# Second FFN of a decoder trunk: TensorE turns an inner pair's product behind both halves of the next pair

## The chip, the cores and the metric

The kernel runs on all 8 cores of one Trainium2 chip, four on each of its two dies. No core exchanges data with another: each works out 128 of the 1024 tokens, and each streams the whole set of weights for itself. The metric is the device time in microseconds (us) of the slowest core. A core has TensorE (PE, matrix products; PEld is its weight load), VectorE (DVE), ScalarE (ACT), GpSimd (POOL) and SyncE (SP, which issues the transfers), each with a program of its own, in strict order, tied to the others by semaphores.

## The reference

Two layers: sliding-window attention and an FFN, then a gated short convolution and an FFN, each behind an RMS norm and with a residual add. Only the second FFN matters here:

```python
def swiglu_ffn(h, w_gate_up, w_down):
    gate, up = jnp.split(h @ w_gate_up, 2, axis=-1)
    return (jax.nn.silu(gate) * up) @ w_down
...
        h = rms_norm(x, ffn_norm[i])
        x = x + swiglu_ffn(h, f_w_gate_up[i], f_w_down[i])
```

With d = 1024 and FF = 2816, a core has 128 tokens, float32 inputs and weights, and `w_gate_up` of 1024 x 5632.

## The kernel before

All weights come as 91 pieces of 128 x 2048 float32 (1 MiB each), in the order of use, into a ring of 12 slots `RAW`. SP issues the load of piece p once TensorE has used piece p - 12 (semaphore `w_used`).

In the second layer each float32 operand is split into a high and a low part, and each product is made of three matmuls (`PASSES`: high x high, high x low, low x high). ScalarE makes the high part of a piece (`split_hi`, line 689, `W_HI<-RAW`, a ring of 5) and VectorE the low part (`split_lo`, line 901, `W_LO<-RAW,W_HI`, in place over `RAW`). `split_hi` of piece p waits until TensorE has used piece p - 5; `split_lo` follows it, and TensorE waits for `split_lo` (semaphore `w_split`).

The second FFN works on 11 inner pairs q = 0..10 (`FF_PAIRS`), each 2 x 128 columns of the gate and the same of the up projection. A pair's weights are two pieces, one for each half of the inner dimension: `pair_half(p, q, h)` runs 12 matmuls (line 653) into PSUM bank q % 4. Then, for each pair:

1. ScalarE: silu of the gate half, `SG<-PS,NS`, once the pair's second half has ended.
2. VectorE: times the up half, `A<-PS,NS,SG` (line 1168), into one of two buffers `A32` (semaphore `mul_done`).
3. TensorE: `inner_transposed(q)`, two 128 x 128 transposes (line 640), which turn the product so that the inner index lies on the partitions. It waits for `mul_done` of its pair, and for `act_lo` of pair q - 2, whose PSUM bank it takes.
4. ScalarE: the high part of the turned product, `AR<-PS` (`transposed_hi`, waits for `t_done`). VectorE: its low part, `AR<-PS,AR` (line 1156, `transposed_lo`).

The order on each engine is written out by hand. ScalarE's turn for pair q is: `split_hi` of the piece five on from the pair's first, `transposed_hi(q - 1)`, silu of q, `split_hi` of the piece six on. VectorE's is the same with `split_lo`, `transposed_lo(q - 1)` and the product of q; for q = 0 and 1 both splits stand behind the product. TensorE begins with the halves (0,0), (1,0), (0,1), (1,1) and `inner_transposed(0)`; the loop below follows. Behind it the down projection takes 11 pieces of 12 matmuls (line 677), the first of them ahead of `inner_transposed(10)`. Its piece n waits for `act_lo` of pair n. Two adds (line 1179) and two stores end the program.

The silu of pair 0 needs the norm's factor, which GpSimd makes with a power (line 1196); pairs 0 and 1 have run on TensorE by the time it is there.

Of the kernel before, what the change touches and what calls it, by code (L numbers as in the profile page):

```python
# [136 lines left out]
def decoder_kernel(nc, ctx, t, out):  # L137
# [142 lines left out]
    def tensor_program(pe):  # L280
# [330 lines left out]
        for c in range(4):  # L611
            h, g = c // 2, c % 2
# [6 lines left out]
        for c in range(4):  # L619
            g, h = c // 2, c % 2  # L620
# [11 lines left out]
        def inner_transposed(q):  # L632

            pe.wait_ge(mul_done, MUL_FFN1 + q + 1)
            if q == 0:
                pe.wait_ge(n_mean, 4)
            if q >= 2:
                pe.wait_ge(act_lo, q - 1)
            for f in range(2):
                i = nc.tensor.transpose(PS[:, T_BANKS[q % 2], f * P:(f + 1) * P], A32[:, q % 2, f, :], IDN)  # L640
            i.then_inc(t_done, 1)

        def pair_half(p, q, h):

            split(p)
            if q >= 4 and h == 0:
                pe.wait_ge(mul_done, MUL_FFN1 + q - 3)
            for k in range(KT // 2 * h, KT // 2 * (h + 1)):
                if q == 0:
                    pe.wait_ge(n_lo, k + 1)  # L650
                for w, a in PASSES:
                    c = 4 * P * (k % (KT // 2))
                    i = mm(PS[:, q % 4, :], HR[:, a, k, :], weight(p, w)[:, c:c + 4 * P],  # L653
                           start=(k == 0 and (w, a) == PASSES[0]), stop=(k == KT - 1 and (w, a) == PASSES[-1]))
            i.then_inc(w_used, 1)
# [7 lines left out]
        for q in range(2, FF_PAIRS):  # L663
            for h in range(2):
                pair_half(GU1 + 2 * q + h, q, h)
                if h == 0:
                    inner_transposed(q - 1)
        for n in range(FF_TILES // 2):
            p = DN1 + n
            split(p)  # L670
# [604 lines left out]
    block.scalar(scalar_program)  # L1275
    block.vector(vector_program)
    block.tensor(tensor_program)


# [110 lines left out]
```

## Time and profile before

| | us |
|---|---|
| two runs: median | 387.2 |
| two runs: lowest, highest | 360.21, 414.19 |
| the profiled execution, its own time | 360.42 |
| its span on the slowest core (core 5) | 358.6 |
| spans of all cores | 355.3 to 358.6 |
| TensorE busy on core 5 | 341.1 (95%) |
| VectorE, ScalarE, GpSimd busy | 171.4, 144.6, 64.9 |
| weights loaded | 98.57 MB in the main queue |

The profiled execution takes 360.42 us, 1.8 us more than the span from the first to the last instruction of its slowest core. Times within the trace count from the start of the core's span. In a timeline a row merges neighbouring instructions of one kind; the time in square brackets is how long the engine stood idle before it, and what it waited for. A matmul's record is longer than the time until the next one starts, since matmuls are pipelined.

### The profile page before, as it was taken

How to read it: one execution, taken by the hardware profiler on the slowest of the kernel's cores; microseconds unless marked ns; L12 is line 12 of the kernel's file. 1: busy time of each engine (PE TensorE's matmuls, PEld its weight loads, DVE VectorE, ACT ScalarE, POOL GpSimd, SP SyncE). 2: the span in 40 equal slices, each digit the busy share in tenths (PEclk: the TensorE clock that was granted, in tenths of full speed). 3: DMA queues.
4: the chain of work that ended last, by engine and by line, in shares of the span. 5: the costliest groups of instructions: out<-in, count | busy, mean ns of one | idle time of the engine just before them, and what ended most of it. 6: DMA issues, size and time to landing. Idle time of an engine off the chain costs nothing.

```text
span 358.6 us, 6108 instructions; the slowest of 8 cores (355.3 to 358.6 us)
## 1 busy us (share of the span) xinstructions
PE 341.1 (95%) x2546; PEld 310.1 (86%) x2546; DVE 171.4 (48%) x292; ACT 144.6 (40%) x246; POOL 64.9 (18%) x81
## 2 busy tenths in 40 slices
PE   0999999999999999999999999999996999999996
PEld 0898888789999999999999999987784888888884
DVE  0543745501212121211000037689879899999851
ACT  2363264553101010100000035596667777787720
POOL 0453536317000000000111127540020000000000
PEclk9999999999999999999999999999996999999999
DMA  7985333349999999999999999999999799998001
GB/s 194 313 292 196 120 120 119 117 150 307 329 336 348 338 338 345 349 347 347 301 333 345 348 349 340 335 355 335 351 329 357 213 352 331 342 342 314 2 0 58
DMA packets 13852, 98.96 MB, mean 276 GB/s; under 512 B 1536, under 2 KB 1536, under 8 KB 1920
## 3 DMA queue, kind: packets, MB, share of 16 engines
q1 hardware_dynamic: 13824, 98.57, 81.2%
q8 instruction: 20, 0.33, 0.3%
q14 instruction: 8, 0.07, 0.1%
HBM read 98.04 MB, written 0.52 MB: 275 GB/s over the span
## 4 chain that ended last, share of the span: by engine, by line
PE 80%; issue 8%; DVE 4%; ACT 3%; DMA 2%; POOL 1%; POOLq 1%; DVEq 0%; ACTq 0%
PE PS L314 33%; PE PS L653 14%; PE PS L326 11%; PE PS L677 8%; PE PS L486 3%; PE PS L353 3%; DMA FIRST<-in_first 2%; PE PS L418 2%; DVE W_LO L901 2%; ACT PR L689 1%; PE PS L440 1%; PE PS L469 1%; DVE PR L1022 1%; PE PS L640 1%; POOLq L1385 1%
## 5 line engine op out<-in xcount | busy, mean ns | idle before, releaser
L314 PE MATMUL PS<-H,RAW 128*128 128x130 f32 x1088 | 124.6, 275 | 0.0
L314 PEld LDWEIGHTS PS<-H,RAW 128*128 128x128 f32 x1088 | 122.7, 190 | 0.5 <-issue 0.3
L901 DVE TENSOR_TENSOR W_LO<-RAW,W_HI 128x2048 fp32r<-128x2048 f32 x41 | 93.7, 2294 | 8.3 <-ACT W_HI L689 7.4
L689 ACT ACTIVATE W_HI<-RAW 128x2048 fp32r<-128x2048 f32 x41 | 77.9, 1912 | 9.3 <-PE PS L677 4.6
L653 PE MATMUL PS<-W_HI,HR 128*128 128x512 f32 x176 | 57.6, 409 | 0.2 <-DVE HR L916 0.2
L1068 DVE TENSOR_TENSOR SUM<-PS,RSB 128x260 f32<-128x260 f32 x30 | 12.7, 427 | 59.8 <-PE PS L314 51.4
L653 PEld LDWEIGHTS PS<-W_HI,HR 128*128 128x128 f32 x176 | 33.5, 196 | 7.3 <-DVE W_LO L901 0.6
L326 PE MATMUL PS<-A,RAW 128*128 128x130 f32 x352 | 39.6, 275 | 0.0
L326 PEld LDWEIGHTS PS<-A,RAW 128*128 128x128 f32 x352 | 39.5, 190 | 0.0
L653 PE MATMUL PS<-W_LO,HR 128*128 128x512 f32 x88 | 35.3, 401 | 0.0
L1190 POOL TENSOR_TENSOR XSQ<-FIRST 128x130 f32<-128x130 f32 (+1 forms) x24 | 11.2, 477 | 120.7 <-DVE FIRST L1061 106.7
L689 ACT ACTIVATE SG<-SUM 128x130 f32<-128x130 f32 x22 | 6.9, 313 | 63.4 <-DVE SUM L1068 63.4
L677 PE MATMUL PS<-W_HI,AR 128*128 128x512 f32 x88 | 27.5, 394 | 0.0
L599 PE MATMUL PS<-W_HI,AR 128*128 128x512 f32 x64 | 20.3, 399 | 0.2 <-DVE AR L1112 0.2
L653 PEld LDWEIGHTS PS<-W_LO,HR 128*128 128x128 f32 x88 | 17.1, 194 | 3.9
L1061 DVE TENSOR_TENSOR FIRST<-FIRST,PS 128x130 f32<-128x130 f32 x8 | 2.3, 291 | 36.2 <-PE PS L326 36.2
L677 PEld LDWEIGHTS PS<-W_HI,AR 128*128 128x128 f32 x88 | 16.5, 188 | 3.5
L689 ACT ACTIVATE PR<-PR,STAT 65x192 f32<-65x192 f32 x32 | 14.1, 443 | 12.2 <-DVE STAT L1028 12.2
L353 PE MATMUL PS<-H,FIRST 128*128 128x258 f32 x32 | 9.2, 456 | 9.1 <-ACT H L689 9.1
L486 PE MATMUL PS<-OH,RAW 128*128 128x130 f32 x128 | 17.2, 282 | 0.6 <-ACT OH L689 0.6
L677 PE MATMUL PS<-W_LO,AR 128*128 128x512 f32 x44 | 17.1, 388 | 0.0
L486 PEld LDWEIGHTS PS<-OH,RAW 128*128 128x128 f32 x128 | 15.2, 190 | 1.4 <-issue 1.0
(118 smaller groups left out, 308.8 us busy)
## 6 DMA issues: line engine op xcount, KB each, us to landing
RAW<-in_weights SPq DMA_DIRECT2D x91, 1024.0 KB, 13.7
FIRST<-in_first SPq DMA_DIRECT2D x1, 1073.5 KB, 7.7
FIRST<-in_first SPq DMA_DIRECT2D x1, 1028.0 KB, 10.8
out_x<-XT SPq DMA_DIRECT2D x2, 256.0 KB, 2.0
TABLES<-in_tables SPq DMA_DIRECT2D x1, 454.0 KB, 11.4
```

The costliest lines, as they stand in the source:

```text
L314: i = mm(PS[:, bank, at:at + n], RAW[p % SLOTS][:, c:c + P], H[:, k, tok], start=(k == 0), stop=(k == KT - 1))
L326: i = mm(PS[:, sums.banks[m % 3], 0:n], RAW[p % SLOTS][:, c:c + P], operand(k), start=(k == 0), stop=(k == sums.kt - 1))
L353: i = mm(PS[:, tile, 0:CTX], WK[k // PER_HALF][:, k % PER_HALF, tile * P:(tile + 1) * P], H[:, k, T_CTX], start=(k == 0), stop=(k == KT - 1))
L418: i = mm(PS[:, 2 + tile, 0:CTX], RAW[TV][:, c:c + P], H[:, k, T_CTX], start=(k == 0), stop=(k == KT - 1))
L486: j = mm(PS[:, OUT_BANKS[b], at:at + FULL], RAW[(TO + i) % SLOTS][:, c:c + P], OH[:, i, t, :], start=(i == 0 and t == 0 and m % 3 == 0), s ...
L599: i = mm(PS[:, bank, :], AR[:, at + k, a, :], weight(p, w)[:, c:c + D // 2], start=(k == 0 and (w, a) == PASSES[0]), stop=(k == KT - 1 and ...
L653: i = mm(PS[:, q % 4, :], HR[:, a, k, :], weight(p, w)[:, c:c + 4 * P], start=(k == 0 and (w, a) == PASSES[0]), stop=(k == KT - 1 and (w, ...
L677: i = mm(PS[:, Y_BANK + h, :], AR[:, k, a, :], weight(p, w)[:, c:c + D // 2], start=(k == 0 and (w, a) == PASSES[0]), stop=(k == FF_TILES ...
L689: return nc.scalar.activation(dst, src, f, **kw)
L901: tt(W_LO[p % SLOTS][:], RAW[p % SLOTS][:], W_HI[:, (p - BB) % RING, :].bitcast(F32), ALU.subtract).then_inc(w_split, 1)
L1068: tt(SUM[:, e % 2, :, :], PS[:, SETS[e % 3]:SETS[e % 3] + 2, 0:FULL], RSB[:, T_FULL].unsqueeze(1).broadcast_to([P, 2, FULL]), ALU.mult).th ...
L1190: tt(XSQ[:, k, tok], x_of(k)[:, tok], x_of(k)[:, tok], ALU.mult).then_inc(n_sq, 1)
```

## The change

In the loop over the pairs 2 to 10, TensorE issues `inner_transposed(q - 1)` behind both halves of pair q instead of between them. Nothing else is changed: no instruction is added or dropped, and no wait is added or dropped.

```diff
         for q in range(2, FF_PAIRS):
             for h in range(2):
                 pair_half(GU1 + 2 * q + h, q, h)
-                if h == 0:
-                    inner_transposed(q - 1)
+            inner_transposed(q - 1)
```

TensorE's order at the first turn of the loop, before. `W_LO2_63` and `W_LO3_64` are the low parts of the first and second half of pair 2, `W_LO4_65` that of the first half of pair 3; line 640 is the transposes of pair 1.

```order
L653 MATMUL PS<-W_LO2_63,HR_79 128x512
L640 MATMUL PS<-TABLES_87,A32_113 128x128 [waits mul_done]
L640 MATMUL PS<-TABLES_87,A32_113 128x128
L653 MATMUL PS<-W_HI_73,HR_79 128x512 [waits w_split]
L653 MATMUL PS<-W_HI_73,HR_79 128x512
L653 MATMUL PS<-W_LO3_64,HR_79 128x512
```

The same place in the changed kernel, from the end of pair 2's first half to the transposes of pair 1 and the start of pair 3 (the inner rows of pair 2's second half only repeat):

```order
L653 MATMUL PS<-W_LO2_63,HR_79 128x512
L653 MATMUL PS<-W_HI_73,HR_79 128x512 [waits w_split]
...
L653 MATMUL PS<-W_LO3_64,HR_79 128x512
L640 MATMUL PS<-TABLES_87,A32_113 128x128 [waits mul_done]
L640 MATMUL PS<-TABLES_87,A32_113 128x128
L653 MATMUL PS<-W_HI_73,HR_79 128x512 [waits w_split]
L653 MATMUL PS<-W_HI_73,HR_79 128x512
L653 MATMUL PS<-W_LO4_65,HR_79 128x512
```

The 12 matmuls of pair 2's second half now stand ahead of the wait for pair 1's product. The same holds for each later pair.

## Rows read from the trace of the kernel before

**Rows 1.** Spans and granted clocks of three cores.
```profile
core 0: 357.7 us, clock 0.995
core 4: 355.3 us, clock 1.000
core 5: 358.6 us, clock 0.989
```
**Rows 2.** TensorE's granted clock in 40 slices, in tenths.
```profile
PEclk9999999999999999999999999999996999999999
```
**Rows 3.** TensorE's waits for line 640, core 5: total, times, longest (us).
```profile
PE PS L640 <- DVE A L1168: 3.2, 1, 3.2
```
**Rows 4.** Timeline of TensorE, core 5: start, length, work.
```profile
269.71 0.39 PE L653 MATMUL PS<-W_LO,HR 128*128 128x512 f32 x1
273.28 0.69 PE L640 MATMUL PS<-TABLES,A 128*128 128x128 f32 x2 [3.18 <-DVE A L1168]
273.62 1.20 PE L653 MATMUL PS<-W_HI,HR 128*128 128x512 f32 x2
...
281.99 0.71 PE L653 MATMUL PS<-W_HI,HR 128*128 128x512 f32 x2
...
287.70 0.71 PE L653 MATMUL PS<-W_HI,HR 128*128 128x512 f32 x2
```
**Rows 5.** Timeline of VectorE, core 5, the same stretch.
```profile
266.20 0.49 DVE L1168 SCALAR_TENSOR_TENSOR A<-PS,NS,SG 128x256 f32<-128x256 f32 x1 [0.96 <-ACT SG L689]
268.00 4.49 DVE L901 TENSOR_TENSOR W_LO<-RAW,W_HI 128x2048 fp32r<-128x2048 f32 x2 [1.32 <-ACT W_HI L689]
272.42 0.42 DVE L1156 TENSOR_TENSOR AR<-PS,AR 128x256 fp32r<-128x256 f32 x1
272.75 0.47 DVE L1168 SCALAR_TENSOR_TENSOR A<-PS,NS,SG 128x256 f32<-128x256 f32 x1
273.14 6.68 DVE L901 TENSOR_TENSOR W_LO<-RAW,W_HI 128x2048 fp32r<-128x2048 f32 x3
280.08 0.47 DVE L1168 SCALAR_TENSOR_TENSOR A<-PS,NS,SG 128x256 f32<-128x256 f32 x1
```
**Rows 6.** Timeline of ScalarE, core 5, the same stretch.
```profile
270.30 5.51 ACT L689 ACTIVATE W_HI<-RAW 128x2048 fp32r<-128x2048 f32 x3
275.70 0.38 ACT L689 ACTIVATE AR<-PS 128x256 fp32r<-128x256 f32 x1
279.12 0.48 ACT L689 ACTIVATE SG<-PS,NS 128x256 f32<-128x256 f32 x1 [3.04 <-PE PS L653]
```
**Rows 7.** Timelines of TensorE and VectorE, core 4.
```profile
271.33 0.44 PE L640 MATMUL PS<-TABLES,A 128*128 128x128 f32 x2 [3.18 <-DVE A L1168]
278.66 0.44 PE L640 MATMUL PS<-TABLES,A 128*128 128x128 f32 x2 [1.40 <-DVE A L1168]
278.13 0.47 DVE L1168 SCALAR_TENSOR_TENSOR A<-PS,NS,SG 128x256 f32<-128x256 f32 x1
```
**Rows 8.** Timelines of TensorE and VectorE, core 0.
```profile
273.90 1.20 PE L653 MATMUL PS<-W_HI,HR 128*128 128x512 f32 x2
281.09 0.71 PE L653 MATMUL PS<-W_HI,HR 128*128 128x512 f32 x2
280.36 0.48 DVE L1168 SCALAR_TENSOR_TENSOR A<-PS,NS,SG 128x256 f32<-128x256 f32 x1
```
**Rows 9.** Busy time by stretch, core 5; behind POOL: PEclk, DMA share, GB/s.
```profile
270.00:280.00 10.00, 6.82 (x19) 5.34 (x19) 10.00 (x8) 6.96 (x8) 0.00 (x0) 0.66 0.82 302
280.00:285.00 5.00, 5.00 (x24) 4.09 (x23) 3.78 (x4) 3.59 (x3) 0.00 (x0) 1.00 0.87 238
285.00:325.00 40.00, 40.00 (x183) 32.78 (x183) 37.19 (x29) 31.31 (x29) 0.00 (x0) 1.00 0.99 339
330.00:355.00 25.00, 25.00 (x111) 20.50 (x110) 14.53 (x8) 9.59 (x5) 0.00 (x0) 1.00 0.03 11
```
**Rows 10.** Instructions that read the weight slots, core 5: first and last start.
```profile
L689 ACT ACTIVATE W_HI<-RAW x41: 1894/1912/1931, 213.8 to 341.8; 128x2048 fp32r<-128x2048 f32 x41
```

## The prediction, made before the changed kernel ran

> **What bounds the kernel now.** I read the views in this order: the cores, the clock by slices, TensorE's waits, the timelines around its one long wait in the second half of the program, and the busy times by stretch behind it. The spans lie 3.3 us apart [rows 1]. In the second FFN TensorE waits once, 3.2 us at line 640, for the product of pair 1 [rows 3]. That wait is followed by the only slice in which the granted clock falls [rows 2]. From 285 us on TensorE is busy in every microsecond, 40.00 of 40.00 and 25.00 of 25.00, at a granted clock of 1.00 [rows 9]. So the end is set by when TensorE gets past the stall, plus a fixed run of matmuls.
>
> The stall in detail, on core 5. The last matmul of half (2,0) starts at 269.71; TensorE then stands idle for 3.18 us until the product of pair 1 is there, at 273.28 [rows 4]. VectorE is not idle meanwhile: from 268.00 to 272.42 it makes two low parts (2.21 us each), then the low part of pair 0, then at 272.75 the product of pair 1 [rows 5]. It makes three more low parts at a stretch (6.68 us) and reaches the product of pair 2 at 280.08. In this stretch VectorE is the late engine: busy 10.00 of 10.00 us, beside 6.82 for TensorE [rows 9].
>
> The clock. Behind the stall core 5 needs from 273.62 to 281.99, 8.37 us, for halves (2,1) and (3,0) and the two transposes behind them; the same amount of work takes 287.70 - 281.99 = 5.71 us at the full clock [rows 4]. The fall to the lower level, 1.2 GHz of 2.4, so cost about 2.7 us. Core 0 needs from 273.90 to 281.09, 7.19 us, for the same, a loss of 1.5 [rows 8]. Core 4 waits as long and keeps its clock at 1.000; it pays instead with a second wait of 1.40 us, for the product of pair 2 [rows 1, 7]. That second wait is the clue to what the change can bring: without the loss at the clock the next thing late is VectorE's product of pair 2.
>
> **The change, part by part.** It adds and removes nothing; 9 groups of two transposes move behind 12 matmuls each. No DMA is issued by a moved step, and POOL and SP have none of them in their order.
>
> *The stall for pair 1's product.* Half (2,1) now fills it. TensorE is free at about 270.1 and needs the low part of that half's piece, the first of the two from 268.00, ready at about 270.3 (268.00 + 2.2 + 0.1) [rows 5]: a wait of 0.2 to 0.6. A half takes about 2.75 us (5.71 less 0.2 for two transposes, by two). Half (2,1) then runs to about 273.05, and the product of pair 1 allows the transposes at 273.28, as before: 0.2 us more of waiting. Then half (3,0) runs to about 276.2 and (3,1) to 279.0; their pieces are the second from 268.00 (ready at 272.5) and the first from 273.14 (ready at 275.5).
>
> *The product of pair 2.* VectorE's order up to it is the same three low parts, low part of pair 1, product, and all its inputs come no later: ScalarE makes the three high parts from 270.30 on, and its copy of pair 1 at 275.70 waits for transposes that stay at 273.28; the silu of pair 2, which waited 3.04 us for TensorE until 279.12 [rows 6], comes earlier. VectorE was never idle between 268 and 280.4, so the product stays at 280.08 [rows 5]. TensorE can go on with matmuls 0.73 us after such a product starts: 280.36 to 281.09 on core 0 [rows 8]. So on core 5 the transposes of pair 2 come at 280.6 and the next matmuls at 280.08 + 0.73 = 280.81, and TensorE has waited 1.6 to 1.7 us.
>
> *What has been gained.* At 280.81 core 5 starts half (4,0). Before, it started half (3,1) at 281.99 [rows 4] and (4,0) one half later, 281.99 + 2.75 = 284.74. The gain is 3.93, say 3.9 us. On core 0 the old start is 281.09 + 2.75 = 283.84 and the new one 281.09: a gain of 2.75, one half [rows 8]. Core 0 had lost less at the clock, so it gains less.
>
> *The later pairs.* Pair q's product now has to be ready one half later, which is easier; the copy and low part of pair q - 1 come one half later, at the end of pair q. VectorE has per pair two low parts, the low part and the product: 2 x 2.21 + 0.33 + 0.39 (start to start) = 5.14 us against TensorE's 5.71, so it catches up 0.57 us a pair. For pair 3: after 280.47 two low parts to 284.9, low part and product to 285.6; TensorE comes to the transposes at 280.81 + 5.5 = 286.3. The margin is 0.7 us and grows. I count no wait here. The low part of the turned pairs is read first by down piece n for pair n, more than a pair's time later, so I cost the later `transposed_hi` and `transposed_lo` at nothing; the cover is the ring of five pieces. If it were gone, the first to be late would be the split of the piece six on, which TensorE wants two pairs (11.4 us) behind the end of pair q and which would be ready about 5.3 us behind it (transposes 0.4, copy 0.37, silu 0.48, high part 1.9, low part 2.2).
>
> *The sum.* Spans: core 5 358.6 - 3.9 = 354.7; core 0 357.7 - 2.75 = 354.95; core 4 355.3 - 2.75 = 352.55, since its product of pair 2 also stays (278.13) [rows 1, 7]. The slowest is core 0, 354.95. With the 1.8 us that the profiled execution took beside its span: **356.8 us**, 1.0% under its 360.42. The two timed runs stand at 360.21 and 414.19; their median, 387.2, is that of two numbers far apart, and I forecast against the lower one, which agrees with the profile. The bounds of this sum: TensorE's waits of 0.2 to 0.6 and 1.7 us are fixed by VectorE, so they are in the sum already; what is open is whether the clock falls in the 1.7 us gap, and a spread of half a microsecond of the cores.
>
> **The rivals.**
>
> *A. The clock falls again, in the new gap.* The new gap of 1.7 us is the sort of thing that lies between core 4's 1.40 us, without a fall, and core 5's 3.18 us, with one [rows 4, 7]. Price by rows: 1.5 us (core 0) to 2.7 (core 5), so 358.3 to 359.5 us. Against it: core 4 had 3.18 and 1.40 us and no fall. Chance 0.09.
>
> *B. The stall goes wholly.* If VectorE's chain were shorter than I read (its product of pair 2 not last), core 0 would gain its 3.2 us and its loss at the clock, 4.7 us: 353.0 + 1.8 = 354.8 us. Against it: VectorE's rows have no gap. Chance 0.05.
>
> *C. The stream of weights takes over.* TensorE takes a piece in 5.71 / 2 = 2.86 us; at 339 GB/s a piece of 1.049 MB takes 3.09 us, and the DMA engines are busy for 0.99 of the time [rows 9]. Their only idle time is 0.18 x 10 + 0.13 x 5 = 2.4 us between 270 and 285, so the last load can move forward by 2.4 us at most. If it set the end, the gain would be 2.4 or less: 358.0 to 360.4 us. Against it: the loads are done by 330, and the last high part starts at 341.8 [rows 9, 10]; with 3.9 us taken off, 8 us of lead are left. Chance 0.07, with the case that the change does nothing for some other reason. The Trainium skill's page "HBM Reference", section "Specifications (TRN2)", speaks against this change: it gives a core about 358 GB/s while both cores of a pair stream, an estimated 2.93 us a piece, so that TensorE could not go faster than the loads; by that rule alone the time would stay at 360.4. The measured 339 GB/s agrees with it as a ceiling, but the lead of the ring makes the rule not bind here.
>
> *D. Slower: VectorE falls behind in every pair.* The copy, low part, silu and high part of each turn now hang together behind the end of a pair. If VectorE stood idle for the copy and silu (0.4 + 0.37 + 0.48 = 1.25 us) in each turn, its turn would be 5.14 + 1.25 = 6.4 us against 5.71, and 8 pairs would lose 0.7 us each: 356.8 + 5.6 = 362.4 us. It decides once VectorE idles for more than 0.57 us a pair without catching up. Against it: the low part of the piece seven on can fill that time, and nothing is needed within 5 us. Chance 0.06. In the same class, and over 2%, is a lower granted clock for the unbroken stretch: the rows have the denser stretch from 285 on at 1.00 with every core at 0.989 or more, so I give it 0.03; at the lower level for that whole stretch the price would run to tens of microseconds.
>
> **How the numbers follow.** The forecast has 0.70, A 0.09, B 0.05, C 0.07, D 0.06, a long low clock 0.03. The predicted time is the forecast's, 356.8. The range takes it with half a microsecond and the spread of executions below, 355.2, and reaches up over A and C to 360.4; what is left out is B, D and the low clock, 0.14, and the edges of the others. About 2% is what a measurement can tell: faster than 353.2 needs more than B, 0.03; slower than 367.6 needs the low clock or a D of double size, 0.04; within 2%, 0.93.
>
> **What would show it.** In the profile of the changed kernel: the wait of 3.18 us at line 640 is gone; a wait of at most 0.6 us for `W_LO` stands ahead of half (2,1); a wait of 1.6 to 1.7 us for the product (line 1168) stands ahead of the third group of transposes, at 280.6 on a core like core 5; PEclk has no slice under 9 in the body and every core shows 1.00 or near; VectorE's product of pair 2 starts 13.9 us behind that of pair 0 as before (266.20 to 280.08 [rows 5]); TensorE has no other wait to the end; cores 0 and 5 end within half a microsecond of each other. The prediction is wrong if the product of pair 2 comes earlier or later than that by more than half a microsecond, if the granted clock still falls, or if waits for `W_LO` or for a load appear behind 285 us.

## The result, and the profile after

| | before | changed |
|---|---|---|
| median of all runs, us | 359.59 (8 runs) | 356.77 (9 runs) |
| lowest, highest | 359.28, 414.19 | 355.9, 380.56 |
| slowest core's span in the profiled execution | 358.6 | 355.0 |

The ratio of the changed kernel to the one before is 0.9913, 95% interval [0.9899, 0.9928]: 0.9% faster, inside the 2% that the forecast calls no difference, and clear of the measurement's noise. The forecast was 356.8 us. Some executions are some per cent longer because the cores of one die or both show a lower granted clock (0.92 in the one of 380.56 us; for the one of 414.19 us no clock is on record): ratios leave them out, and where only some cores of a profiled execution show it, I read the others.

The cores of the changed kernel, which answer to [rows 1]:

```profile
core 0: 353.0 us, clock 0.999
core 4: 353.7 us, clock 1.000
core 5: 355.0 us, clock 1.000
```

Its granted clock by slices, which answers to [rows 2]:

```profile
PEclk9999999999999999999999999999999999999999
```

The slice at 6 is gone. TensorE's timeline on core 5 (start, length, work, idle before it), which answers to [rows 4]:

```profile
273.59 0.44 PE L640 MATMUL PS<-TABLES,A 128*128 128x128 f32 x2
273.78 0.71 PE L653 MATMUL PS<-W_HI,HR 128*128 128x512 f32 x2
...
279.09 0.39 PE L653 MATMUL PS<-W_LO,HR 128*128 128x512 f32 x1
280.92 0.44 PE L640 MATMUL PS<-TABLES,A 128*128 128x128 f32 x2 [1.43 <-DVE A L1167]
281.11 0.71 PE L653 MATMUL PS<-W_HI,HR 128*128 128x512 f32 x2
...
286.68 0.38 PE L640 MATMUL PS<-TABLES,A 128*128 128x128 f32 x2
```

VectorE's timeline on core 5, the products of pairs 0 to 3 alone (line 1167 here, 1168 before), which answers to [rows 5]:

```profile
266.51 0.49 DVE L1167 SCALAR_TENSOR_TENSOR A<-PS,NS,SG 128x256 f32<-128x256 f32 x1 [0.96 <-ACT SG L688]
...
273.06 0.47 DVE L1167 SCALAR_TENSOR_TENSOR A<-PS,NS,SG 128x256 f32<-128x256 f32 x1
...
280.39 0.47 DVE L1167 SCALAR_TENSOR_TENSOR A<-PS,NS,SG 128x256 f32<-128x256 f32 x1
...
285.51 0.47 DVE L1167 SCALAR_TENSOR_TENSOR A<-PS,NS,SG 128x256 f32<-128x256 f32 x1
```

The wait of 3.18 us before pair 1's transposes has gone; a wait of 1.43 us stands before pair 2's. The product of pair 2 starts 280.39 - 266.51 = 13.88 us behind that of pair 0, to the hundredth what it was (280.08 - 266.20). VectorE's chain has not moved; when the chain lets TensorE go, TensorE has one more half done. The product of pair 3 starts at 285.51 and TensorE comes for it at 286.68 without a wait.

The chain of waits of the changed kernel, core 5 (start, length, what), shows who sets the end in this stretch:

```profile
266.38 1.91 ACT W_HI L688
268.29 0.02 issue
268.31 4.49 DVE W_LO L900 x2
272.81 0.33 DVE AR L1155
273.14 0.39 DVE A L1167
273.53 2.93 DVE W_LO L900 x2
276.47 1.38 issue
277.85 2.28 DVE W_LO L900
280.13 0.34 DVE AR L1155
280.47 0.40 DVE A L1167
280.87 0.04 issue
280.92 0.44 PE PS L640 x2
281.35 5.48 PE PS L653 x24
```

From the first low part, at 268.31, to the product of pair 2 it is VectorE, from there on TensorE. The row "issue" of 1.38 us is time to which this view gives no cause; VectorE's own timeline has it busy there without a gap (one row of 6.68 us from 273.45, as in [rows 5]). Ahead of 268.31 VectorE had stood idle for 1.3 us until ScalarE's high part was there [rows 5], so the 13.88 us hold that wait too. TensorE's waits on core 5 (total, times, longest) hold two rows for this stretch, where [rows 3] had 3.2 us for line 640:

```profile
PE PS L640 <- DVE A L1167: 1.4, 1, 1.4
...
PE PS L653 <- DVE W_LO L900: 0.2, 1, 0.2
```

The second is for the low part ahead of half (2,1). The stretch behind 285 us by engines (the last three numbers are granted clock, DMA share and GB/s), which answers to [rows 9], is as full as before:

```profile
285.00:325.00 40.00, 40.00 (x185) 32.75 (x184) 38.23 (x32) 31.38 (x29) 0.00 (x0) 1.00 0.99 342
```

**A measure that leaves the start out.** Cores reach the second FFN up to 2.8 us apart within one execution (pair 0's product starts between 264.30 and 267.11 on the six cores that are read in the experiment of the filled gap below), and which core is late changes from one to the next. So I also use, for a single core, the time from the start of pair 0's product to the end of its span. Before: core 5 358.6 - 266.20 = 92.4 us, core 0 357.7 - 266.48 = 91.2. Changed: core 5 355.0 - 266.51 = 88.5, core 0 353.0 - 264.71 = 88.3. Over all eight cores it is 91.1 to 92.5 us before and 88.3 to 88.6 in the changed kernel. The gain is 3.9 us on the core whose clock had fallen deeply and 2.9 on the one with the shallow fall; core 4, without a fall, goes from 91.05 to 353.7 - 265.20 = 88.5 us and gains 2.55.

### The profile page after: what moved, and what is told of

Same layout as the page of the kernel before. It is cut to its first block, busy times and chain, and to the rows that moved or that the text cites. A ratio compares the mean times of both kernels' runs of the same rounds, so it can differ in the third digit from the quotient of the medians.

```text
span 355.0 us, 6108 instructions; the slowest of 8 cores (353.0 to 355.0 us)
## 1 busy us (share of the span) xinstructions
PE 339.3 (96%) x2546; PEld 308.3 (87%) x2546; DVE 170.0 (48%) x292; ACT 144.5 (41%) x246; POOL 64.8 (18%) x81
## 4 chain that ended last, share of the span: by engine, by line
PE 78%; issue 8%; DVE 6%; ACT 3%; DMA 2%; POOL 1%; POOLq 1%; DVEq 0%; ACTq 0%
PE PS L314 33%; PE PS L326 11%; PE PS L653 11%; PE PS L676 9%; DVE W_LO L900 3%; PE PS L486 3%; PE PS L353 3%; DMA FIRST<-in_first 2%; PE PS L418 2%; ACT PR L688 1%; PE PS L440 1%; PE PS L469 1%; DVE PR L1021 1%; POOLq L1384 1%; PE PS L452 1%
## 5 line engine op out<-in xcount | busy, mean ns | idle before, releaser
L653 PE MATMUL PS<-W_HI,HR 128*128 128x512 f32 x176 | 55.6, 397 | 0.5 <-DVE W_LO L900 0.2
L653 PEld LDWEIGHTS PS<-W_HI,HR 128*128 128x128 f32 x176 | 32.1, 188 | 7.5 <-DVE W_LO L900 1.3
L653 PE MATMUL PS<-W_LO,HR 128*128 128x512 f32 x88 | 34.4, 390 | 0.0
L353 PEld LDWEIGHTS PS<-H,FIRST 128*128 128x128 f32 x32 | 7.8, 248 | 10.4 <-ACT H L688 8.7
```

The lines of the kernel that those rows point to most:

```text
L353: i = mm(PS[:, tile, 0:CTX], WK[k // PER_HALF][:, k % PER_HALF, tile * P:(tile + 1) * P], H[:, k, T_CTX], start=(k == 0), stop=(k == KT - 1))
```

## The experiments

Theory: VectorE's chain from pair 0's product to pair 2's (13.88 us) is the floor of this stretch. The change lets TensorE do one half more before it runs into that floor, and it takes away the fall of the clock. Rivals: the one wait for pair 1's product was the whole loss; each later pair gives its share; the clock alone was the loss; the remaining wait is latency, not VectorE's work.

### Which pairs have to be moved

Each of these four kernels was timed in two rounds, and in both TensorE was granted only 0.85 to 0.92 of its clock on the mean of every core; the kernel before took 398.2 and 402.3 us beside them, against 359.6 otherwise. Their times decide none of the forecasts, which are for the full clock; what their traces can tell is where TensorE waits. The edit on the kernel before; only the condition on q differs from one to the next:

```diff
             for h in range(2):
                 pair_half(GU1 + 2 * q + h, q, h)
-                if h == 0:
+                if h == 0 and not (q == 2):
                     inner_transposed(q - 1)
+            if q == 2:
+                inner_transposed(q - 1)
```

**Pair 2 alone** (`q == 2`).

> The change for pair 2 alone: the transposes of pair 1 stand behind both halves of pair 2, all later ones between the halves as before. Theory (VectorE's chain up to the product of pair 2 is the floor, and TensorE can only use it if it has enough matmuls ahead of that wait): half (3,1) now stands behind the wait for pair 2's product, so TensorE waits 1.4 + 2.7 = 4.1 us there; if the clock holds the time is 356.8 + 2.75 = 359.5 us, the same as before, and if it falls behind so long a wait another 1.5 to 2.7 us, 361 to 362.2. Rival (the one wait of 3.18 us for pair 1's product was the whole loss, and it is removed here as in the full change): 356.8 us.

> The change for pair 2 alone, once more, where TensorE's clock is granted in full. Theory: TensorE stands 4.1 us before the product of pair 2, and since 2.55 us of standing still was enough to lower the clock in the run with the later product, it falls here: 356.8 + 2.75 + 1.5 to 2.7 = 361 to 362.2 us, slower than the kernel before; 359.5 if it holds. Rival (the wait for pair 1's product was the whole loss): 356.8 us.

Measured: medians of 397.08 beside 398.23 for the kernel before on the same chip, and 402.25 beside 402.3. Core 7 of the first profiled execution, TensorE at the transposes of pairs 1 and 2:

```profile
293.69 0.43 PE L640 MATMUL PS<-TABLES,A 128*128 128x128 f32 x2
...
300.44 0.48 PE L640 MATMUL PS<-TABLES,A 128*128 128x128 f32 x2 [3.17 <-DVE A L1170]
```

VectorE on the same core, the products of pairs 0 and 2:

```profile
286.04 0.48 DVE L1170 SCALAR_TENSOR_TENSOR A<-PS,NS,SG 128x256 f32<-128x256 f32 x1 [0.96 <-ACT SG L691]
...
299.92 0.47 DVE L1170 SCALAR_TENSOR_TENSOR A<-PS,NS,SG 128x256 f32<-128x256 f32 x1
```

Pair 1's transposes wait no more (293.69, no bracket), and the wait stands before pair 2's, 3.17 us. The product of pair 2 again starts 13.88 us behind that of pair 0. This speaks against the rival that one wait was the whole loss: the wait went one pair on. My 4.1 us for it was for the full clock; at the lower one TensorE comes later (2.3 to 3.2 us over all 16 cores of the two profiled executions). Whether the whole would be slower than before at the full clock stays open.

**Pairs 2 and 3** (`q <= 3`).

> The change for pairs 2 and 3, the later ones as before. Theory: the wait for pair 2's product is as in the full change (1.4 us), but half (4,1) now stands behind the wait for pair 3's product. VectorE is 0.64 us ahead of TensorE there in the full change, so the wait is 2.75 - 0.64 = 2.1 us and the time 356.8 + 2.1 = 358.9. Rival (only the first pair's wait matters): 356.8.

> The change for pairs 2 and 3, once more at the full clock. Theory: waits of 1.4 us for pair 2's product and 2.1 us for pair 3's; 358.9 us if the clock holds behind 2.1 us, 360.4 to 361.6 if it falls. Rival (only the first wait matters): 356.8.

Measured: 396.02 beside 398.23, and 400.8 beside 402.3. Core 7 of the first profiled execution had 0.97 of its clock over 20 us of this stretch, close enough to the full one to set its waits beside the expected ones. Its timeline:

```profile
292.10 0.74 PE L653 MATMUL PS<-W_HI,HR 128*128 128x512 f32 x2 [0.29 <-DVE W_LO L903]
...
295.03 0.44 PE L640 MATMUL PS<-TABLES,A 128*128 128x128 f32 x2
...
302.36 0.49 PE L640 MATMUL PS<-TABLES,A 128*128 128x128 f32 x2 [1.24 <-DVE A L1170]
...
307.48 0.44 PE L640 MATMUL PS<-TABLES,A 128*128 128x128 f32 x2 [1.78 <-DVE A L1170]
```

and its busy time, granted clock, DMA share and GB/s in that stretch:

```profile
286.00:306.00 20.00, 18.18 (x79) 0.97 1.00 343
```

Expected were waits of 1.4 and 2.1 us; there are 1.24 and 1.78, and 1.40 and 1.58 on core 6. The clock was lower at the second (0.91 from 301 to 306 us on both cores), so TensorE comes to it later. Two moved pairs do not clear the waits either; on the cores at 0.81 the wait for pair 2's product is gone and one of 0.83 us stands before pair 3's.

**Pairs 2 to 7** (`q <= 7`).

> The change for pairs 2 to 7, pairs 8 to 10 as before. Theory: VectorE catches up 0.57 us a pair, from 0.64 at pair 3 to 2.9 at pair 7, which is more than one half of 2.75, so going back to the old place at pair 8 costs nothing: 356.8 us, as the full change. Rival (part of the gain comes from each later pair, by where its transposes stand among the matmuls; 3 of 9 pairs undone): 356.8 + 2.8 x 3 / 9 = 357.7.

> The change for pairs 2 to 7, once more at the full clock. Theory: 356.8 us, as the full change, with one wait of 1.4 us at line 640 and at most 0.1 us at pair 8. Rival (each later pair gives its share): 357.7.

Measured: 395.21 beside 398.23, and 399.85 beside 402.3. No core of either profiled execution waits at line 640 at all. With TensorE slower, VectorE's chain is ahead of it from the start, and nothing comes back at pair 8 where the old place returns. That agrees with the theory but does not test its margin of 0.1 us at pair 8, which holds for the full clock.

**Pairs 8 to 10 alone** (`q >= 8`).

> The change for pairs 8 to 10 alone. Theory: no wait is there to remove, so the time is that of the kernel before, 359.6 us, with its wait of 3.2 us for pair 1's product. Rival (each pair gives its share): 359.6 - 0.9 = 358.7.

> The change for pairs 8 to 10 alone, once more at the full clock. Theory: the kernel before's time, ratio 1.000, with its wait of 3.2 us for pair 1's product. Rival (each pair gives its share): ratio 0.9974.

Measured: 397.06 beside 398.23, and 401.2 beside 402.3. The wait for pair 1's product is there on all 16 cores (1.5 to 2.5 us), as the theory wants. The time, though, is 1.2 and 1.1 us under the kernel before, near the 0.9 us that the rival gives. The single times overlap (395.8 to 398.1 against 396.9 to 399.5), and at such clocks I do not take this for an effect; that late pairs give something is not excluded.

### What the clock alone was worth

12 matmuls whose product is thrown away (into a PSUM bank that is free there) stand ahead of pair 1's transposes in the kernel before:

```diff
                 if h == 0:
+                    if q == 2:
+                        for k in range(12):
+                            mm(PS[:, Y_BANK, :], HR[:, 0, k % KT, :], HR[:, 0, 0:4, :].rearrange("p k n -> p (k n)"), start=(k == 0), stop=(k == 11))
                     inner_transposed(q - 1)
```

> The kernel before with 12 more matmuls of 512 columns, whose product is thrown away, ahead of the transposes of pair 1: TensorE works through 2.75 us of the 3.18 us in which it stood idle, and nothing else is changed. It asks what the clock alone was worth. Theory (both the clock and the wait were covered in part by VectorE's chain, and the floor is its product of pair 2): the clock stays at 1.00 and a wait of 1.4 us appears for pair 2's product instead, half (3,1) starts 0.73 us behind that product on every core. Cores whose clock fell deep gain 1.2 us, the others nothing: 358.4 to 359.4 us, ratio 0.997 to 1.000. Rival (the fall of the clock was the whole loss): 356.9 us, ratio 0.992. Both want a granted clock of 1.00; they differ in the time.

Measured: the one execution with a clock of 1.000 on all eight cores took 360.66 us, beside 360.46, the median of the kernel before; six cores of the profiled execution show a clock of 0.999 or 1.000. Core 0, the 12 added matmuls, TensorE's transposes of pairs 1 and 2 and the next matmuls:

```profile
268.40 2.88 PE L669 MATMUL PS<-HR 128*128 128x512 f32 x12
271.74 0.44 PE L640 MATMUL PS<-TABLES,A 128*128 128x128 f32 x2 [0.46 <-DVE A L1171]
...
279.07 0.44 PE L640 MATMUL PS<-TABLES,A 128*128 128x128 f32 x2 [1.44 <-DVE A L1171]
279.26 0.71 PE L653 MATMUL PS<-W_HI,HR 128*128 128x512 f32 x2
```

VectorE on the same core, the product of pair 2:

```profile
278.54 0.48 DVE L1171 SCALAR_TENSOR_TENSOR A<-PS,NS,SG 128x256 f32<-128x256 f32 x1
```

The clock stays up, and a wait of 1.44 us for pair 2's product takes the place of the time saved: half (3,1) starts 0.72 us behind that product. From pair 0's product to the end it is 355.8 - 264.66 = 91.1 us on core 0 and 91.1 to 91.3 on all six. Before it was 92.2 to 92.5 on the five cores that fell deeply and 91.1 to 91.3 on the other three; in the changed kernel it is 88.3 to 88.6. So keeping the clock gives a deeply fallen core about 1.1 us and the others nothing. The rival that the clock was the whole loss (356.9 us) falls. My range for the time (358.4 to 359.4) missed by 1.3 us. The core that is late at the start sets the time (pair 0's product at 267.11 on core 5 here, against 266.48 on the latest core before), which my range left out; that this is the whole of the 1.3 us is not shown, as it is one time.

### VectorE 1.2 us later

```diff
             if q < 2:
                 split_lo(p + AHEAD)
+            if q == 1:
+                tt(Y[:], Y[:], Y[:], ALU.add)
             split_lo(p + 1 + AHEAD)
```

> The changed kernel with one more operation on VectorE (Y = Y + Y, 128 x 1024 float32, a buffer that is no longer used, about 1.1 us) between the two low parts behind pair 1's product. Theory: the product of pair 2 comes 1.1 us later and the end with it: TensorE's wait there grows from 1.4 to 2.5 us, 357.9 us, ratio to before 0.995. Rival (the remaining wait is not VectorE's work but the latency of the silu and the semaphores, so that its engine has room): 356.8 us, ratio 0.991.

Measured: no execution under 361.9 us. Six cores of the profiled execution show a clock of 0.994 to 0.999. Core 3, VectorE's products of pairs 0 and 2 and the added operation:

```profile
265.36 0.48 DVE L1167 SCALAR_TENSOR_TENSOR A<-PS,NS,SG 128x256 f32<-128x256 f32 x1 [0.96 <-ACT SG L688]
...
274.50 1.22 DVE L1172 TENSOR_TENSOR Y<-Y 128x1024 f32<-128x1024 f32 x1
...
280.37 0.48 DVE L1167 SCALAR_TENSOR_TENSOR A<-PS,NS,SG 128x256 f32<-128x256 f32 x1
```

TensorE at the transposes of pairs 2 and 3, on core 3:

```profile
280.90 0.44 PE L640 MATMUL PS<-TABLES,A 128*128 128x128 f32 x2 [2.53 <-DVE A L1167]
...
286.69 0.38 PE L640 MATMUL PS<-TABLES,A 128*128 128x128 f32 x2
```

The same on core 7:

```profile
279.81 0.64 PE L640 MATMUL PS<-TABLES,A 128*128 128x128 f32 x2 [2.57 <-DVE A L1167]
280.11 1.20 PE L653 MATMUL PS<-W_HI,HR 128*128 128x512 f32 x2
...
287.19 0.38 PE L640 MATMUL PS<-TABLES,A 128*128 128x128 f32 x2
```

The operation's record is 1.22 us long, and it puts the product of pair 2 off by 1.13 us (280.37 - 265.36 = 15.01, against 13.88). The wait grew by the same, from 1.40 to 2.53, and so did the end: on core 3 it is 355.0 - 265.36 = 89.6 us from pair 0's product, 1.1 more than the 88.5 of the same core in the changed kernel. The rival (slack in VectorE) falls. What I had not put into the number is the clock: behind a gap of 2.55 us it fell on four of the six cores. Core 7 needs 287.19 - 279.81 = 7.38 us from one group of transposes to the next, core 3 5.79. So 1.1 us on VectorE cost the four fallen cores 2.5 to 3.3 us (91.1 to 91.6 against 88.3 to 88.6), and the expected 357.9 us was missed.

### The product ahead of both splits, in the changed kernel

VectorE's part of the edit; ScalarE's has the same form:

```diff
             if q:
-                if q > 1:
-                    split_lo(p + AHEAD)
                 transposed_lo(q - 1)
...
-            if q < 2:
-                split_lo(p + AHEAD)
+            split_lo(p + AHEAD)
             split_lo(p + 1 + AHEAD)
```

> The changed kernel, and on ScalarE and VectorE both splits of every turn stand behind the silu and the product, as they already do for pairs 0 and 1 (before, one of them stood ahead from pair 2 on). No work is added. Theory: the product of pair 2 comes one low part (2.2 us) earlier, ahead of the end of half (3,1), so the last wait of 1.4 us goes; the low part of the piece behind it is ready about 1.7 us before TensorE wants it. 355.4 us, ratio to before 0.988. Rival (the piece for half (4,1) becomes late in its place): a wait for W_LO ahead of half (4,1) or (5,1), 356.0 to 357.5.

Measured: 355.21 and 355.60 us in the two executions at the full clock, beside 360.46 for the kernel before; ratio 0.9865 [0.9846, 0.9885]. Core 2, the slowest, TensorE at the transposes of pairs 1 and 2:

```profile
273.68 0.44 PE L640 MATMUL PS<-TABLES,A 128*128 128x128 f32 x2
...
279.45 0.38 PE L640 MATMUL PS<-TABLES,A 128*128 128x128 f32 x2
```

VectorE's products of pairs 0 and 2 (line 1162 here) on the same core:

```profile
266.60 0.48 DVE L1162 SCALAR_TENSOR_TENSOR A<-PS,NS,SG 128x256 f32<-128x256 f32 x1 [0.96 <-ACT SG L688]
...
278.27 0.47 DVE L1162 SCALAR_TENSOR_TENSOR A<-PS,NS,SG 128x256 f32<-128x256 f32 x1
```

The product of pair 2 starts 278.27 - 266.60 = 11.67 us behind that of pair 0, 2.2 us earlier than 13.88, and there is no wait at line 640 any more. The only wait for a low part is the one of 0.3 us ahead of half (2,1); the rival (a late piece) falls. From pair 0's product to the end: 353.4 - 266.60 = 86.8 us, 1.7 less than the 88.5 of the changed kernel. This version is the fastest of the three. Its interval does not overlap that of the changed kernel (0.9846 to 0.9885, 0.9899 to 0.9928), though each was timed against its own runs of the kernel before, and it too is less than 2% faster than the kernel before.

### The same order of VectorE and ScalarE, with TensorE's order as before

> The kernel before with the order on ScalarE and VectorE of the last experiment alone; TensorE's order is untouched. Theory: the wait for pair 1's product stays (3.2 us) and the clock may fall behind it; the product of pair 2 is early, so the start of half (3,1) is set by TensorE: cores with the deep fall gain nothing, so the slowest core stays at 359.3 to 359.6 us, ratio 0.997 to 1.000; a core without a fall gains 1.4. Rival (VectorE's order was the loss, whatever TensorE's order): 358.2 or less.

The edit is that of the last experiment on the kernel before. Measured: 360.5 us, ratio 0.9999 [0.9987, 1.0011]. TensorE's transposes of pairs 1 and 2 on core 1, whose clock stayed at 1.000:

```profile
271.48 0.44 PE L640 MATMUL PS<-TABLES,A 128*128 128x128 f32 x2 [3.21 <-DVE A L1163]
...
277.25 0.38 PE L640 MATMUL PS<-TABLES,A 128*128 128x128 f32 x2
```

The same on core 0, whose clock fell (0.989):

```profile
273.28 0.69 PE L640 MATMUL PS<-TABLES,A 128*128 128x128 f32 x2 [3.20 <-DVE A L1163]
...
281.76 0.38 PE L640 MATMUL PS<-TABLES,A 128*128 128x128 f32 x2
```

The wait of 3.2 us is there, the one for pair 2's product is not. The core without a fall gains 1.5 us (353.9 - 264.40 = 89.5, against 355.3 - 264.25 = 91.05 on core 4 of the kernel before, which had the second wait [rows 1, 7]); the deeply fallen cores set the time, and they gain next to nothing (358.4 - 266.20 = 92.2 on core 0, against 92.2 to 92.5). So the same reordering is worth nothing to the time of the kernel before and 1.7 us, from pair 0's product, in the changed one. It is the fall of the clock that hides it in the kernel before: on the core without a fall it counts there as well. TensorE's order matters because it decides whether there is a gap long enough for that fall.

## Why the prediction was right, point by point

- **The stall for pair 1's product.** Forecast: gone, with waits of 0.2 to 0.6 us for the low part and about 0.2 at the transposes. Measured: 0.25 to 0.30 us for the low part and no wait listed at the transposes, which come 0.53 us behind the start of the product as before.
- **The floor.** Forecast: pair 2's product 13.88 us behind pair 0's as before. Measured 13.88 in the changed kernel, and the same to 0.01 us in the five kernels with another order or more work on TensorE, at granted clocks from 0.81 to 1.00. The added operation put it 1.1 us later and the new order of VectorE 2.2 us earlier, and the end followed by 1.1 us (where the clock held) and 1.7 us. This is the step on which the rest stands, and it is shown.
- **The new wait.** Forecast 1.6 to 1.7 us, measured 1.40 to 1.43 on all eight cores. The term was oversized by about 0.2 us, and the transposes came where I had them. The last matmul of half (3,1) starts at 279.09 on core 5 and its record ends 0.39 us later, where the profile begins to count the wait; I counted from the time at which a next matmul could have started (279.0, which is 279.3 in this execution, where pair 0's product is 0.31 us later). It has no effect on the sum, since the floor sets the time.
- **The gain.** Forecast 3.9 us on core 5 and 2.75 on cores 0 and 4; measured from pair 0's product, 3.9, 2.9 and 2.55.
- **The later pairs.** No wait, as forecast; the margin at pair 3 is 286.68 - (285.51 + 0.53) = 0.64 us against 0.7.
- **The clock.** No fall in the gap of 1.4 us on any core. The price of rival A is real: where the added operation on VectorE made the gap 2.55 us, four of six cores fell and needed 1.5 to 2.1 us more from pair 0's product to the end than the two that did not (91.1 to 91.6 against 89.5 and 89.6).
- **The sum.** 356.8 against 356.77 us. It fits better than its parts: the step that missed is which core is the slowest. I had core 0 at 354.95 and core 5 at 354.7; measured are 353.0 and 355.0. I took the starts of the cores to be fixed, and they are not: pair 0's product starts on core 0 at 266.48 before and at 264.71 now, and on core 5 at 266.20 and 266.51. On core 0 a shorter wait of TensorE for its first operand goes with it (9.1 us before, 6.9 now); on core 5 it does not explain the shift. Which core is late changes from one execution to the next, so the forecast that cores 0 and 5 end within half a microsecond of each other was wrong. That the latest core began this stretch at 266.51, as late as the latest one before (266.48), is luck: undisturbed executions of the changed kernel lie between 355.9 and 357.1 us, and an agreement to 0.03 us says nothing beyond that.
- **The loads.** The Trainium skill's page "HBM Reference", section "Specifications (TRN2)", gives about 358 GB/s for a core of a streaming pair; by that rule the loads would have held the time. The trace shows 342 GB/s at a share of 0.99 behind 285 us, and 3.6 us less span: the rate agrees as a ceiling, but no engine waited for a load in this FFN, since the loads run ahead in the ring.

Open: whether moving pair 2 alone is slower than the kernel before at the full clock, how many pairs have to be moved there, and whether pairs 8 to 10 give anything.

## What to carry to other kernels

When a wait of the bound engine is to be filled with work from behind it, ask for the time at which the other engine's chain reaches the next product, and count the gain from there: here the gap of 3.2 us and a fall of the clock worth up to 2.7 gave 2.55 to 3.9 us by core, because the other engine's next product stood fast. Look first for an order on the waited-for engine that puts the products others wait for ahead of work with slack; in the kernel before it paid only on a core whose clock had not fallen, and in the changed one on all. Move all the steps or enough of them: with one step moved, the wait stood before the next (seen at a lowered clock only).

## What the runs showed of the hardware

- Whether a gap on TensorE lowers its clock is not the same on all cores. Gaps of 1.40 to 1.43 us never did in the changed kernel (eight cores), gaps of 2.53 to 2.57 us did on four of six, and gaps of 3.2 us on seven of eight cores in both kernels that had them at the full clock. What a fall costs differs too: from one group of transposes to the next it was 8.48 us on core 0 of the last experiment (281.76 - 273.28), against 5.77 on core 1 without a fall (277.25 - 271.48); in the kernel before it was 8.37 us on core 5 and 7.19 on core 0, against 5.71 at the full clock [rows 4, 8].
- In the runs of the first four experiments TensorE's granted clock stood at 0.81 over long stretches (from 285 to 306 us on core 0 of the first profiled execution with pairs 2 and 3 moved), a third value beside the full one and the half of it. Otherwise the kernel before shows means of 0.989 to 1.000 on all eight cores, with the same matmuls. The Trainium skill's page "TensorE: Matmul & The Clock Gate", section "Part 1: The HAM clock gate (the "warmup" mystery)", names a peak-current limit that takes a die to 13/16 of the clock, 81%; the rows agree in the value. VectorE's chain kept its 13.88 us through it.
